# A hybrid decoder layer on eight cores: the block transposes of normalised rows moved from TensorE to the DMA engines

## The chip, the cores and the metric

The kernel runs on the 8 cores of one Trainium2 chip, each on its own share of the batch, with no traffic between cores. The metric is the device time of the slowest core in microseconds (us), the median of several executions. A profile is one more execution, with the instruction trace of every core.

## The reference, cut to what matters

```python
# per layer, alpha = 2 ** 0.25
x <- LN1(alpha*x + 0.5*SwiGLU_1(x))
x <- LN2(alpha*x + W_out[ attention group | HGRN2 group ](x @ W_in))
x <- LN3(alpha*x + 0.5*SwiGLU_2(x))
# x_prompt (16, 2048, 1024), x_sample (128, 8, 1024); D_FF = 2816
# attention: 8 heads of 64, 2 kv heads, window 128, ALiBi, one sink per head
# HGRN2: 4 heads, state 128 x 128, chunks of 64
```

The outputs are the rows, the HGRN2 states and the last 128 key and value rows. A matmul on TensorE contracts over the partitions, so the rows x (tokens on partitions) must be turned into blocks with the 1024 features on partitions before each projection: `xT[p, k, t] = x[t, 128 k + p]`. This case is about how that turning is done for the results of LN1 (x1) and of LN2 (x2).

## The kernel before, in words

A core has 4224 token rows: eight tiles (0 to 7) of 512 rows (four blocks m of 128) and tile 8, called SAMPLE, of one block. Every engine runs a program of its own, written out by hand in a fixed order (`pe_prog`, `act_prog`, `dve_prog`, `pool_prog`, `sp_prog`); events (`then_inc`, `wait_ge`) order them against each other. `full[b]` and `evac[b]` count fills and evacuations of PSUM bank b.

**Stages.** Stage A is SwiGLU_1 with LN1, the mixer follows (projection by W_in, attention, HGRN2, W_out, LN2), stage C is SwiGLU_2 with LN3. First, `phase1` runs stage A for tiles in GROUPS = (0, 1, SAMPLE), (2, 3), (4, 5), (6,), so that tiles of a group share the weight pieces. Then come the mixers of tiles 0 to 7. Each consists of `project(t)`, 22 chunks of 8 matmuls, and then 38 slots in which a dense stage runs (stage A of tile 7 in mixer 0, stage C of tile t-1 in mixer t) with the steps of attention and HGRN2 between its matmuls, and then W_out. The sample tile and the last stages C end the run.

**A unit** (`w13_unit`, line 484) is 16 matmuls of 512 columns, one half for the gate and one for the up part, in two neighbouring PSUM banks: banks 0 and 1 for an even unit, 2 and 3 for an odd one. ScalarE empties the gate bank (`silu`), VectorE the other (`hidden`). A weight piece of 1 MB serves two units of each tile of the group.

**Weights** pass through three buffers `wst`, filled by `ring(kind, tile, piece)` on SP's queue; each fill waits until the piece three before it has been consumed by TensorE. `load_ln` refills `lnbuf` (gains and offsets, two loads of 512 KB) once all rows of the stage before are normalised. SP issues all these, the row loads and stores and the copies of x1 in one order, so that whatever waits holds up all behind it. POOL converts the fp32 weights during the first stage and issues its own DMAs.

**Normalised rows.** VectorE normalises a block into `xres[:, m, :]` (fp32). It is cast to bf16 in the single buffer `xb`: by VectorE in phase 1 (`xb_copy`, line 1200), by ScalarE later (`cast`, line 835). TensorE turns xb by eight 128x128 transposes into PSUM bank 7 (`x_transpose`, line 472), and ScalarE copies the bank: x1 to a staging place and from there by SP to DRAM (`x1Td`, already turned) (`x1_copy`, `store_x1T`), x2 directly to `xTa`, the operand of stage C (`x2_copy`, line 830). The next cast into xb waits for the transposes of the row before. `load_x1T(t)` loads the turned x1 of a tile into `xTb`, the operand of `project(t)`, after the last chunk of the projection before.

In `project(t)` ScalarE's order is: cast of x2 row 0; then the evacuations of chunks 0, 1, 2, ..., with the copy of row m and the cast of row m+1 behind chunks 2, 6, 10 (and the last copy behind 14). Chunk i uses bank i mod 7. Chunks 0 to 3 are the forget gate, 4 to 7 the HGRN2 query, 8 to 11 the output gate, 12 to 15 the input, 16 and 17 value and key, 18 to 21 the attention query. Query and output gate are emptied by ScalarE (tanh into `sil`) and VectorE together.

At the end of a group of phase 1, `late_rows` normalises the last row behind VectorE's first `hidden` of the next group and casts it behind the second. SP's order there:

```python
ring(*nxt, pieces[3])      # waits until the next group's piece 0 is consumed
load_next(*rw[-2])         # waits for the cast of that row, loads its next x
load_next(*rw[-1])
```

Of the kernel before, what the change touches and what calls it, by code (L numbers as in the profile page):

```python
# [12 lines left out]
D = 1024  # L13
# [187 lines left out]
def emit(tab):  # L201
# [37 lines left out]
    x1Td = nc.dram_tensor("x1Td", [9, 128, 8, 512], BF16).ap()  # L239
# [110 lines left out]
    x1T_out, x1T_in = ev("x1T_out"), ev("x1T_in")  # L350
# [90 lines left out]
    def pe_prog(e):  # L441
# [24 lines left out]

        def x_transpose(which, ti, m):
            claim(7)
            ok = cast_ok(which, ti)
            e.wait_ge(ok.sem, ok.at(which, ti, m))  # L470
            for kc in range(8):
                ins = e.transpose(psT7[:, blk(kc)], xb[:, blk(kc)], identb[:])
            ins.then_inc(full[7].sem, full[7].up(which, ti, m))
# [135 lines left out]
        def wait_xTa(which, ti):  # L609
            b = 6 if which == "xT" else 7  # L610
            for m in range(NB_[ti]):
                e.wait_ge(evac[b].sem, evac[b].at(which, ti, m))

        def phase1(i):
            g = GROUPS[i]
            feats = rows(GROUPS[i + 1] if i + 1 < len(GROUPS) else (7,))
            for u, (ti, j) in enumerate(units(g)):
                if i == 0 and u == 2:
                    for ti_, m in rows(g[1:]):
                        feat_stage(ti_, m)  # L620
                if j == 0:
                    wait_xTa("xT", ti)
                w13_unit("A", ti, j)
                if i and u in (0, 3):
                    late_transpose(i - 1, u == 3)
            rw = rows(g)
            for r, (ti, m) in enumerate(rw):
# [4 lines left out]
                if r >= 2:  # L632
                    x_transpose("x1", *rw[r - 2])

        def late_transpose(i, second):

            x_transpose("x1", *rows(GROUPS[i])[-1 if second else -2])

        def project(t):

            e.wait_ge(x1T_in.sem, x1T_in.at(t))
            for i, (p, c) in enumerate(in_chunks(t)):
                in_chunk(t, p, c)
                if t and i in (2, 6, 10, 14):
                    x_transpose("x2", t - 1, i // 4)
                if t == 0 and i in (1, 3):
                    late_transpose(len(GROUPS) - 1, i == 3)
# [23 lines left out]
        def mixer(t):  # L671
# [7 lines left out]
            for n in range(NSLOT):  # L679
# [7 lines left out]
                if stg == "A" and n in (30, 34):  # L687
                    x_transpose("x1", d, (n - 30) // 4)
            for m in range(4):
                wout_unit(t, m)  # L690
                if stg == "A" and m in (0, 2):
                    x_transpose("x1", d, 2 + m // 2)

        def mixer_sample():
# [83 lines left out]
            x_transpose("x2", t, 0)  # L778
# [22 lines left out]
    def staging(ti):  # L801

        return xTa if ti == 7 else (qq, hT[:, 14:22, :], xTs)[group_of("A", ti).index(ti)]
# [6 lines left out]
    def act_prog(e):  # L810
        xb_before = [("x1", *rows(GROUPS[-1])[-1])]
# [7 lines left out]
        def x1_copy(ti, m):  # L819
            e.wait_ge(full[7].sem, full[7].at("x1", ti, m))  # L820
            if m == 0 and ti in PHASE1 and ti == group_of("A", ti)[0] != 0:
                e.wait_ge(x1T_out.sem, x1T_out.at(GROUPS[GROUPS.index(group_of("A", ti)) - 1][-1]))
            e.copy(out=staging(ti)[:, :, blk(m)], in_=psT7[:, :].rearrange("p (k t) -> p k t", k=8)).then_inc(
                evac[7].sem, evac[7].up("x1", ti, m))

        def x2_copy(t, m):
            e.wait_ge(full[7].sem, full[7].at("x2", t, m))
            if t == 0 and m == 0:
                e.wait_ge(x1T_out.sem, x1T_out.at(7))
            e.copy(out=xTa[:, :, blk(m)], in_=psT7[:, :].rearrange("p (k t) -> p k t", k=8)).then_inc(evac[7].sem, evac[7].up("x2", t, m))  # L830
# [43 lines left out]
        def in_evac(t, p, c):  # L874
# [12 lines left out]
            elif p == P_Q:  # L887
                if t == 0 and c == 0:
                    e.wait_ge(x1T_out.sem, x1T_out.at(PHASE1[-1]))
# [88 lines left out]
        def phase1(i):  # L978
            g = GROUPS[i]
            feats = rows(GROUPS[i + 1] if i + 1 < len(GROUPS) else (7,))  # L980
            for u, (ti, j) in enumerate(units(g)):
# [4 lines left out]
                if i and u in (0, 3):  # L986
                    late_copy(i - 1, u == 3)
# [3 lines left out]
            for r, (ti, m) in enumerate(rw):  # L991
                if r < len(feats):
                    xT_copy(*feats[r])
                if r >= 2:
                    x1_copy(*rw[r - 2])
                rstd("A", ti, m)

        def late_copy(i, second):
            x1_copy(*rows(GROUPS[i])[-1 if second else -2])

        def project(t):
# [3 lines left out]
            for i, (p, c) in enumerate(in_chunks(t)):  # L1005
# [4 lines left out]
                if t and i in (2, 6, 10, 14):  # L1010
                    x2_copy(t - 1, i // 4)
                    if i < 14:
                        cast("x2", t - 1, i // 4 + 1)
                if t == 0 and i in (1, 3):
                    late_copy(len(GROUPS) - 1, i == 3)
# [33 lines left out]
        def mixer(t):  # L1049
# [4 lines left out]
            for n in range(NSLOT + 1):  # L1054
# [6 lines left out]
                if stg == "A" and n in (31, 35):  # L1061
                    x1_copy(d, (n - 31) // 4)
# [3 lines left out]
            if stg == "A":  # L1066
                x1_copy(d, 2)
                cast("x1", d, 3)
                x1_copy(d, 3)

        def mixer_sample():
# [56 lines left out]
            x2_copy(t, 0)  # L1128
# [22 lines left out]
    def dve_prog(e):  # L1151
# [63 lines left out]
        def in_query(t, c):  # L1215
            b = IN_BANK[t, P_HQ, c]
            if t == 0 and c == 0:
                e.wait_ge(x1T_out.sem, x1T_out.at(PHASE1[-1]))
# [14 lines left out]
        def hidden(stg, ti, j):  # L1233
# [4 lines left out]
            if stg == "A" and j == 14 and ti == group_of(stg, ti)[0] != 0:  # L1238
                e.wait_ge(x1T_out.sem, x1T_out.at(GROUPS[GROUPS.index(group_of(stg, ti)) - 1][-1]))
# [383 lines left out]
    def sp_prog(e):  # L1623
# [19 lines left out]
        def store_x1T(ti):  # L1643
            N = NB_[ti] * 128
            e.wait_ge(evac[7].sem, evac[7].at("x1", ti, NB_[ti] - 1))
# [273 lines left out]
```

## Time and profile before

| | us |
|---|---|
| median of 3 executions | 2842.03 |
| lowest and highest | 2841.75 and 3053.63 |
| the profiled execution, its own time | 2811.74 |
| its span, slowest core (7) | 2810.2 |
| spans of the eight cores | 2795.4 to 2810.2 |
| mean granted TensorE clock of the cores | 0.959 to 0.963 |

The span goes from the first to the last instruction of a core. The profiled execution took 30 us less than the median of the timed ones, so differences are to be taken within one kind of figure. Times in rows count from the start of the span of core 7.

### The profile page before, as it was taken

To read this page: it belongs to the slowest core of one execution; us is meant where nothing else is said; L and a number is where in the kernel's file an instruction comes from. 1 tells how busy PE (TensorE), PEld (TensorE's weight loads), DVE (VectorE), ACT (ScalarE), POOL (GpSimd) and SP (SyncE) were. 2 spreads that over 40 slices of the span, in tenths; PEclk is the share of its full clock that TensorE was granted. 3 is DMA by queue.
4 is the path that set the end of the run, shared out by engine and by line. 5 is a ranking of instruction groups with operands and counts; after the bars stand their busy time and mean duration, and the time that the engine had idled before them with its cause. 6 is when DMAs were issued, how large, how long until landed. Compare 5 with 4: busy or idle time off the path is not lost.

```text
span 2810.2 us, 44974 instructions; the slowest of 8 cores (2795.4 to 2810.2 us)
## 1 busy us (share of the span) xinstructions
PE 2584.6 (92%) x14472; PEld 1250.0 (44%) x14472; DVE 1433.7 (51%) x2444; ACT 817.5 (29%) x1692; POOL 188.4 (7%) x334
## 2 busy tenths in 40 slices
PE   4999999999989999999999999999999999988236
PEld 2555444544434444444444444444444444443124
DVE  1335412511523557558567676585675665714442
ACT  2111211211111433433424315324343253211221
POOL 0000000000000001001010010010010100100000
PEclk9999999999999999999999999999999999999557
DMA  8996893792683533724425335334254253352424
GB/s 232 245 223 151 181 184 92 169 182 81 128 210 128 177 131 129 254 106 165 165 92 197 136 112 192 121 141 167 98 181 150 97 194 136 111 204 95 137 66 173
DMA packets 93502, 430.68 MB, mean 153 GB/s; under 512 B 12832, under 2 KB 31136, under 8 KB 58400
## 3 DMA queue, kind: packets, MB, share of 16 engines
q1 hardware_dynamic: 86272, 387.70, 40.6%
q0 software_dynamic: 7008, 40.11, 10.5%
q8 instruction: 128, 2.10, 0.3%
q14 instruction: 94, 0.77, 0.1%
HBM read 407.98 MB, written 87.56 MB: 176 GB/s over the span
## 4 chain that ended last, share of the span: by engine, by line
PE 82%; DMA 6%; issue 4%; DVE 4%; SPq 2%; ACT 1%; POOL 1%; DVEq 0%; POOLq 0%; ACTq 0%
PE ps L484 44%; PE ps L498 22%; PE ps L519 4%; DMA wst<-scr_win 3%; PE ps L511 3%; PE ps L605 1%; PE ps L536 1%; DVE xres L1187 1%; DMA mixT<-xin 1%; DVE st L1177 1%; DMA wst<-scr_w13a 1%; DMA wst<-scr_w13b 1%; PE ps L582 1%; PE ps L569 1%; PE ps L559 1%
## 5 line engine op out<-in xcount | busy, mean ns | idle before, releaser
L484 PE MATMUL ps<-xTa,wst 128*128 128x512 bf16 (+1 forms) x4928 | 1042.2, 370 | 34.8 <-DMA wst<-scr_w13a 12.7
L484 PEld LDWEIGHTS ps<-xTa,wst 128*128 128x128 bf16 x4928 | 464.0, 99 | 571.7 <-issue 65.6
L498 PE MATMUL ps<-Wbig,hT 128*128 128x512 bf16 x2332 | 517.2, 379 | 0.0
L498 PEld LDWEIGHTS ps<-Wbig,hT 128*128 128x128 bf16 x2332 | 222.9, 98 | 263.7 <-issue 6.8
L1240 DVE TENSOR_TENSOR hT<-sil,ps 128x512 bf16<-128x512 f32 (+1 forms) x132 | 81.9, 620 | 387.6 <-PE ps L484 374.9
L871 ACT ACTIVATE sil<-ps 128x512 f32<-128x512 f32 (+1 forms) x220 | 117.4, 533 | 537.4 <-PE ps L484 537.4
L1169 DVE SCALAR_TENSOR_TENSOR xres<-ps,xres 128x512 f32<-128x512 f32 x198 | 133.3, 687 | 224.0 <-PE ps L498 216.2
L484 PE MATMUL ps<-xTb,wst 128*128 128x512 bf16 x1056 | 235.0, 381 | 0.0
L1208 DVE SCALAR_TENSOR_TENSOR sil<-sil,ps 128x512 f32<-128x512 f32 x176 | 120.8, 686 | 221.3 <-ACT sil L848 220.0
L519 PE MATMUL ps<-xTb,wst 128*128 128x512 bf16 (+1 forms) x968 | 198.7, 363 | 8.7 <-DMA wst<-scr_win 5.4
L848 ACT ACTIVATE sil<-ps 128x512 f32<-128x512 f32 x176 | 105.1, 597 | 308.3 <-PE ps L484 308.2
L484 PEld LDWEIGHTS ps<-xTb,wst 128*128 128x128 bf16 x1056 | 103.7, 98 | 125.7 <-issue 2.2
L1212 DVE TENSOR_TENSOR hT<-sil,ps 128x512 bf16<-128x512 f32 x176 | 121.0, 687 | 57.2 <-PE ps L484 52.4
L1240 DVE TENSOR_TENSOR arena<-sil,ps 128x512 bf16<-128x512 f32 (+1 forms) x88 | 51.6, 587 | 179.8 <-PE ps L484 179.1
L511 PE MATMUL ps<-wst,xTb 128*128 128x512 bf16 x520 | 122.2, 390 | 21.5 <-DMA wst<-scr_win 16.6
L519 PEld LDWEIGHTS ps<-xTb,wst 128*128 128x128 bf16 x968 | 90.0, 100 | 104.1 <-issue 15.1
L1177 DVE BATCH_NORM_STATS2 st<-xres 128x6 f32<-128x512 f32 x198 | 126.3, 679 | 0.0
L498 PE MATMUL ps<-Wbig,arena 128*128 128x512 bf16 x572 | 125.6, 379 | 0.0
L605 PE MATMUL ps<-wst,mixT 128*128 128x512 bf16 x528 | 118.7, 386 | 1.0 <-ACT mixT L1125 1.0
L1282 DVE TENSOR_TENSOR arena<-arena,cst_sb 128x512 bf16<-128x512 f32 x124 | 80.1, 686 | 62.9 <-ACT arena L938 62.9
L1193 DVE SCALAR_TENSOR_TENSOR xres<-xres,rsD,lnbuf 128x1024 f32<-128x1024 f32 x66 | 84.8, 1284 | 23.0 <-DVE xres L1187 12.8
L1571 POOL TENSOR_SCALAR sm<-sm 128x1 f32<-128x1 f32 x33 | 7.7, 233 | 1249.7 <-ACT arena L964 1249.7
(179 smaller groups left out, 2305.2 us busy)
## 6 DMA issues: line engine op xcount, KB each, us to landing
wst<-scr_w13b SPq DMA_DIRECT2D x99, 1024.0 KB, 5.2
wst<-scr_win SPq DMA_DIRECT2D x54, 1024.0 KB, 7.0
wst<-scr_w13a SPq DMA_DIRECT2D x44, 1024.0 KB, 5.5
lnbuf<-lnp SPq DMA_DIRECT2D x38, 512.0 KB, 6.0
wst<-scr_wout SPq DMA_DIRECT2D x18, 1024.0 KB, 4.9
xres<-xin SPq DMA_DIRECT2D x33, 512.0 KB, 10.7
x1d<-xres SPq DMA_DIRECT2D x33, 512.0 KB, 6.0
xres<-x1d SPq DMA_DIRECT2D x33, 512.0 KB, 3.6
```

The source lines that it names most:

```text
L484: ins = e.matmul(ps[b][:, 0:N], lhsT=W[:, kc * 512 + u * 256 + c * 128:kc * 512 + u * 256 + (c + 1) * 128], rhs=x_[:, kc, 0:N], start=(kc ...
L498: ins = e.matmul(ps[b][:], lhsT=hT_of(stg, ti)[:, j, blk(m)], rhs=Wbig[:, j * 1024 + h * 512:j * 1024 + (h + 1) * 512], start=(j == 0), st ...
L511: ins = e.matmul(ps[b][:], lhsT=xTb[:, kc, blk(c)], rhs=W[:, kc * 512:(kc + 1) * 512], start=(kc == 0), stop=(kc == 7))
L519: ins = e.matmul(ps[b][:, 0:N], lhsT=W[:, kc * 512 + c * 128:kc * 512 + (c + 1) * 128], rhs=xTb[:, kc, 0:N], start=(kc == 0), stop=(kc == 7))
L605: ins = e.matmul(ps[b][:], lhsT=mixT[:, c, blk(m)], rhs=W[c // 4][:, (c % 4) * 1024 + hf * 512:(c % 4) * 1024 + (hf + 1) * 512], start=(c ...
L848: e.activation(out=sil[j % 2][:], in_=ps[b][:], func=AF.Tanh, scale=0.5).then_inc(tanh_ok.sem, tanh_ok.up("w13", ti, j))
L871: e.activation(out=sil[b // 2][:, 0:N], in_=ps[b][:, 0:N], func=AF.Silu).then_inc(evac[b].sem, evac[b].up("w13", stg, ti, j))
L1169: e.scalar_tensor_tensor(out=xres[:, m, h * 512:(h + 1) * 512], in0=ps[b][:], scalar=scale / ALPHA, in1=xres[:, m, h * 512:(h + 1) * 512], ...
L1177: ins = e.bn_stats(out=st6[:, 6 * h:6 * h + 6], in_=xres[:, m, h * 512:(h + 1) * 512])
L1208: e.scalar_tensor_tensor(out=s_, in0=s_, scalar=1.0, in1=ps[b][:], op0=ALU.add, op1=ALU.mult).then_inc(evac[b].sem, evac[b].up("w13", stg, ...
L1212: e.tensor_tensor(out=hT[:, j, :], in0=s_, in1=ps[b + 1][:], op=ALU.mult).then_inc(evac[b + 1].sem, evac[b + 1].up("w13", stg, ti, j))
L1240: e.tensor_tensor(out=hT_of(stg, ti)[:, j, 0:N], in0=sil[b // 2][:, 0:N], in1=ps[b][:, 0:N], op=ALU.mult).then_inc(evac[b].sem, evac[b].up ...
```

## The change

x1 no longer passes through TensorE: its cast row is stored as it is, in bf16, to a new DRAM tensor `x1b` (`store_x1`), and `load_x1T` turns it with a transposing DMA while loading. x2 is turned by a transposing DMA from xb in SBUF to xTa (`turn_x2`), one for each row, issued by SP. All `x_transpose`, `x1_copy`, `x2_copy`, `late_transpose`, `late_copy` and `store_x1T` go, and with them the waits for the staging places. The next cast into xb now waits until the row before has been stored (x1) or turned (x2): `xb_free`. The diff, cut to its core:

```diff
-    x1Td = nc.dram_tensor("x1Td", [9, 128, 8, 512], BF16).ap()
+    x1b = nc.dram_tensor("x1b", [NT, D], BF16).ap()
...
         def wait_xTa(which, ti):
             for m in range(NB_[ti]):
+                if which == "xT":
+                    e.wait_ge(evac[6].sem, evac[6].at("xT", ti, m))
+                else:
+                    e.wait_ge(x2T_in.sem, x2T_in.at(ti, m))
...
+    def xb_free(e, before):
+        which, ti, m = before[0]
+        if which == "x1":
+            e.wait_ge(x1b_out.sem, x1b_out.at(ti, m))
+        else:
+            e.wait_ge(x2T_in.sem, x2T_in.at(ti, m))
...
         def cast(which, ti, m):
             e.wait_ge(xr_ok.sem, xr_ok.at("A" if which == "x1" else "B", ti, m))
-            e.wait_ge(full[7].sem, full[7].at(*xb_before.pop()))
+            xb_free(e, xb_before or [("x1", *rows(GROUPS[-1])[-1])])
+            xb_before.clear()
             e.copy(out=xb[:], in_=xres[:, m, :]).then_inc(xba_ok.sem, xba_ok.up(which, ti, m))
...
         def xb_copy(which, ti, m):
-                e.wait_ge(full[7].sem, full[7].at(*xb_before.pop()))
+                xb_free(e, [xb_before.pop()])
...
+        def store_x1(ti, m):
+            ok = cast_ok("x1", ti)
+            r0 = ROW0[ti] + m * 128
+            e.wait_ge(ok.sem, ok.at("x1", ti, m))
+            e.dma_start(out=x1b[r0:r0 + 128, :], in_=xb[:]).then_inc(x1b_out.sem, x1b_out.dma(ti, m))
...
         def load_x1T(t):
             N = NB_[t] * 128
-            e.wait_ge(x1T_out.sem, x1T_out.at(group_of("A", t)[-1]))
+            e.wait_ge(x1b_out.sem, x1b_out.at(t, NB_[t] - 1))
...
-            e.dma_start(out=xTb[:, :, 0:N], in_=x1Td[t][:, :, 0:N]).then_inc(x1T_in.sem, x1T_in.dma(t))
+            e.dma_start_transpose(out=xTb[:, :, 0:N], in_=x1b[ROW0[t]:ROW0[t] + N, :]).then_inc(x1T_in.sem, x1T_in.dma(t))
+
+        def turn_x2(ti, m):
+            e.wait_ge(xba_ok.sem, xba_ok.at("x2", ti, m))
+            e.dma_start_transpose(out=xTa[:, :, blk(m)], in_=xb[:]).then_inc(x2T_in.sem, x2T_in.dma(ti, m))
...
         def mixer(t):
             stg, d = dense_of(t)
             for i in range(3 if t else 5, 6):
+                if t:
+                    turn_x2(t - 1, i - 3)
                 ring("I", t, IN[i])
...
+            if t:
+                turn_x2(t - 1, 3)
...
             def load_next(ti, m):
-                e.wait_ge(xb_ok.sem, xb_ok.at("x1", ti, m))
+                store_x1(ti, m)
                 load_row(xin, "A", next_user(ti, m), m)
...
         for i in range(3, 6):
+            turn_x2(7, i - 3)
             ring("I", SAMPLE, IN[i])
+        turn_x2(7, 3)
...
         load_ln(18)
+        turn_x2(SAMPLE, 0)
```

## Rows read from the trace of the kernel before

**Rows 1.** The page, part 1: busy time of each engine.

```profile
PE 2584.6 (92%) x14472; PEld 1250.0 (44%) x14472; DVE 1433.7 (51%) x2444; ACT 817.5 (29%) x1692; POOL 188.4 (7%) x334
```

**Rows 2.** Groups by line of the whole run: busy, mean ns, idle before, releaser.

```profile
L472 PE MATMUL ps<-identb,xb 128*128 128x128 bf16 x528 | 41.0, 222 | 9.5 <-ACT xb L835 9.5
...
L835 ACT CAST xb<-xres 128x1024 bf16<-128x1024 f32 x37 | 38.9, 1051 | 144.5 <-DVE xres L1193 139.7 <-PE ps L591 4.8
```

**Rows 3.** Order of time on TensorE, projection of tile 3: start, us, [idle before, releaser].

```profile
1493.40 5.34 PE L519 MATMUL ps<-xTb,wst 128*128 128x512 bf16 x24
1498.58 0.61 PE L472 MATMUL ps<-identb,xb 128*128 128x128 bf16 x8
1499.03 7.07 PE L519 MATMUL ps<-xTb,wst 128*128 128x512 bf16 x32
...
1517.22 5.34 PE L511 MATMUL ps<-wst,xTb 128*128 128x512 bf16 x24 [1.59 <-DMA wst<-scr_win]
...
1536.63 7.07 PE L484 MATMUL ps<-xTa,wst 128*128 128x512 bf16 x32 [1.03 <-ACT qq L890]
```

**Rows 4.** Order of time on ScalarE, same stretch.

```profile
1501.60 1.05 ACT L835 CAST xb<-xres 128x1024 bf16<-128x1024 f32 x1 [1.26 <-DVE xres L1193]
...
1515.88 0.61 ACT L856 ACTIVATE sil<-ps 128x512 f32<-128x512 f32 x1
...
1530.96 0.58 ACT L890 CAST qq<-ps 128x512 bf16<-128x512 f32 x1
...
1535.69 0.59 ACT L890 CAST qq<-ps 128x512 bf16<-128x512 f32 x1 [1.14 <-PE ps L519]
```

**Rows 5.** Order of time on SP's DMA queue, same stretch: start, us of issue.

```profile
1507.34 0.33 SPq L1629 DMA_DIRECT2D lnbuf<-lnp  x1
...
1508.30 7.78 SPq L1673 DMA_DIRECT2D wst<-scr_win  x3
```

**Rows 6.** DMA issues of 1508.2 to 1508.5: KB each, median us to landing.

```profile
wst<-scr_win SPq DMA_DIRECT2D x1, 1024.0 KB, 8.7
```

**Rows 7.** The page, part 6: DMA issues of the whole run.

```profile
lnbuf<-lnp SPq DMA_DIRECT2D x38, 512.0 KB, 6.0
...
y<-xres SPq DMA_DIRECT2D x33, 512.0 KB, 2.7
...
st_s<-xres SPq DMA_DIRECT2D x64, 64.0 KB, 1.6
```

**Rows 8.** Order of time on SP's DMA queue, start of the sample mixer.

```profile
2605.84 4.91 SPq L1725 DMA_DIRECT2D ck_s<-ck_in  x1
```

**Rows 9.** Order of time on TensorE after each group of the first stage.

```profile
326.29 7.07 PE L484 MATMUL ps<-xTa,wst 128*128 128x512 bf16 x32
...
561.36 7.07 PE L484 MATMUL ps<-xTa,wst 128*128 128x512 bf16 x32
...
814.40 15.97 PE L484 MATMUL ps<-xTa,wst 128*128 128x512 bf16 x66 [12.69 <-DMA wst<-scr_w13a]
...
936.68 10.48 PE L511 MATMUL ps<-wst,xTb 128*128 128x512 bf16 x40 [4.75 <-DVE qq L1220]
```

**Rows 10.** Order of time on SP's DMA queue, same places.

```profile
326.08 4.67 SPq L1673 DMA_DIRECT2D wst<-scr_w13a  x1
...
788.56 2.98 SPq L1673 DMA_DIRECT2D wst<-scr_w13a  x1
```

**Rows 11.** DMA issues of 326 to 327, 561 to 562.5 and 788 to 789.

```profile
wst<-scr_w13a SPq DMA_DIRECT2D x1, 1024.0 KB, 23.2
...
xres<-xin SPq DMA_DIRECT2D x1, 512.0 KB, 18.5
...
wst<-scr_w13a SPq DMA_DIRECT2D x1, 1024.0 KB, 25.6
```

**Rows 12.** Order of time on TensorE, first units of the last two tiles.

```profile
2475.96 4.26 PE L484 MATMUL ps<-xTa,wst 128*128 128x512 bf16 x19 [1.39 <-DMA wst<-scr_w13b]
...
2756.17 7.22 PE L484 MATMUL ps<-xTa,wst 128*128 128x128 bf16 x96 [1.46 <-ACT xTa L830]
```

More of the change, by code:

```diff
@@ L465, in feat_stage @@
             ins.then_inc(full[6].sem, full[6].up("xT", ti, m))
[L467 to L473, printed above, removed]
         def w13_unit(stg, ti, j):
@@ L609, in wait_xTa @@
         def wait_xTa(which, ti):
-            b = 6 if which == "xT" else 7
             for m in range(NB_[ti]):
-                e.wait_ge(evac[b].sem, evac[b].at(which, ti, m))
+                if which == "xT":
+                    e.wait_ge(evac[6].sem, evac[6].at(which, ti, m))
+                else:
+                    e.wait_ge(x2T_in.sem, x2T_in.at(ti, m))
         def phase1(i):
@@ L631, in phase1 @@
                     feat_stage(*feats[r])
[L632 to L637, printed above, removed]
         def project(t):
@@ L810, in act_prog @@
     def act_prog(e):
-        xb_before = [("x1", *rows(GROUPS[-1])[-1])]
+        xb_before = []
         sil_before = [[], []]
@@ L817, in xT_copy @@
                 evac[6].sem, evac[6].up("xT", ti, m))
[L819 to L830, printed above, removed]
         def cast(which, ti, m):
             e.wait_ge(xr_ok.sem, xr_ok.at("A" if which == "x1" else "B", ti, m))
-            e.wait_ge(full[7].sem, full[7].at(*xb_before.pop()))
+            xb_free(e, xb_before or [("x1", *rows(GROUPS[-1])[-1])])
+            xb_before.clear()
             e.copy(out=xb[:], in_=xres[:, m, :]).then_inc(xba_ok.sem, xba_ok.up(which, ti, m))
@@ L985, in phase1 @@
                 silu("A", ti, j)
-                if i and u in (0, 3):
-                    late_copy(i - 1, u == 3)
             if i == 0:
@@ L993, in phase1 @@
                     xT_copy(*feats[r])
-                if r >= 2:
-                    x1_copy(*rw[r - 2])
                 rstd("A", ti, m)
-        def late_copy(i, second):
-            x1_copy(*rows(GROUPS[i])[-1 if second else -2])
         def project(t):
@@ L1009, in project @@
                     in_evac(t, p, c)
[L1010 to L1015, printed above, removed]
+                if t and i in (2, 6, 10):
+                    cast("x2", t - 1, i // 4 + 1)
                 if (p, c) == (P_KV, 0) and (t % 4 == 3 or t == SAMPLE):
@@ L1127, in mixer_sample @@
             cast("x2", t, 0)
-            x2_copy(t, 0)
         def init():
@@ L1707, in mixer @@
                 if stg == "A":
-                    e.wait_ge(xba_ok.sem, xba_ok.at("x1", d, m))
+                    store_x1(d, m)
                 load_row(x1d, "B", t, m)
-            if t == 0:
-                store_x1T(7)
             if t % 4 == 3:
@@ L1763, in group @@
                 store_row(x1d, "A", ti, m)
-                if r >= 2 and r - 2 < len(rw) - 2 and rw[r - 2][1] == NB_[rw[r - 2][0]] - 1:
-                    store_x1T(rw[r - 2][0])
                 if r < len(rw) - 2:
```

32 lines of the change are left out of this document (1 added, 31 removed).

## The prediction, made before the changed kernel ran

> **What bounds the kernel now.** I read the page's busy shares first. TensorE is busy for 2584.6 of 2810.2 us and nothing else comes near it [rows 1], so time is won where TensorE does less or waits less, and lost where it waits more. The groups by line come next: they price what the change takes off TensorE. Then I read four timelines of one stretch, the projection of tile 3, since the eight mixers repeat it, and last the places where one group of the first stage ends and the next begins. There the reader should look not at who is busy, but at the order on SP's queue: which DMA is issued when, and how long it lies behind others before it lands.
>
> **What is taken off.** TensorE issued 528 transposes of 128x128, 8 for each of the 66 normalised rows, 41.0 us busy in all [rows 2]. Between 1498.58 and 1499.03 eight of them take 0.45 us of TensorE's order [rows 3]. The 33 rows of the first normalisation lie between matmuls that nothing else holds, so 33 x 0.45 = 14.9 us come off the path. The 33 of the second would give as much, but only where the projection is TensorE's to set, which the next part denies. The evacuations (about 1.0 us each on ScalarE) go too. At tile 0 the query's evacuation no longer waits until the staging buffer has been stored: TensorE waited 4.75 us for that [rows 9]. Now VectorE's last cast waits there for a store, but seven PSUM banks let TensorE run on, and I cost that wait at nothing; without that cover it is back at 4.75. Off: 19.7 us. The load of x1 and its store keep their bytes. The transposing load has 4096 runs of 256 bytes where the store before wrote long rows; priced below, it takes some 10.5 us of SP's time right after a projection, while three weight pieces, 32 matmuls or 7 us of TensorE each [rows 9], lie loaded. Nothing for it; if the cover fails, 8 x 10 us.
>
> **What is put in their place: one buffer, and a DMA in its loop.** xb is a single buffer. Before, a cast into it waited for TensorE's transposes of the row before, which take half a microsecond. Now the second stage's cast waits until turn_x2 of the row before has *landed*, and that DMA is issued by SP, in order, behind whatever SP put on the same queue. What queues behind the waiting cast is the whole of ScalarE's evacuation of the projection, for the cast stands in the middle of it.
>
> Price of one turn: the trace shows no transposing DMA. Nearest rows: a 64 KB transfer lands in 1.6 us and one of 512 KB in 2.7 [rows 7], which are the ends for a turn of 256 KB alone if it moves as a plain copy. Issue isn't free: ck_s<-ck_in has 16 x 120 rows of 512 bytes and holds SP for 4.91 us [rows 8], 2.56 ns for a row; a turn is 1024 runs of 128 elements if each block's row is one, so 2.6 us of issue (ends: 0.33 us, as a plain issue in rows 5, and 2.6). I take 2.6 for the issue and 1.6 from there to landing, 4.2 for a lone turn, since many short runs are what ck_in has. Behind other transfers I add its bytes: the two lnbuf loads and the weight piece, 2 MB issued from 1507.34, have landed by 1508.30 + 8.7 = 1517.0 [rows 5, 6], so 1 MB costs 4.8 us and a turn's 256 KB 1.2.
>
> The Trainium skill weighs against this choice from two sides. "VectorE: DVE Perf Modes", The three transpose paths, gives 1309 ns for one 128x128 block through the DMA's crossbar against 390 on TensorE, and its rules send a 128x128 transpose to TensorE where PSUM will do; eight blocks one after the other would be an estimate of 10.5 us for a turn. "Advanced Engine Details and Errata", X-Bar Transpose (TRN2), says that such DMAs are as fast as regular ones. No row of this trace shows which; the sum here goes by the plain rows, and the block-by-block reading is a rival below.
>
> Now step through tile 3's projection. Cast 0 is early. SP can't issue turn 0 before load_ln, which waits until all four rows are normalised and goes out at 1507.34 [rows 5]; turn 0 takes piece 4's place at 1508.30. The lnbuf loads land 6.0 us after issue [rows 7], 1513.3, so turn 0 lands at 1513.3 + 1.2 = 1514.5. Cast 1 began at 1501.60 before [rows 4]; now it ends at 1515.5. Turn 1 is issued until 1518.1 and lands 1.6 later, 1519.7 (the weight piece, moved back by turn 0, lands at 1518.2 and doesn't hold it longer). Cast 2 ends at 1520.8, turn 2 is issued until 1523.4 and lands at 1525.0, cast 3 ends at 1526.1. Before, ScalarE was past cast 3 at 1515.88 [rows 4]: 10.2 us late. What it had to do from there to the first query evacuation took 15.1 us, nearly without idle; less one evacuation of x2, 14.1: 1540.2. Four query casts of 0.5 us bring 1542.2, and TensorE, which waits for the last of them (it started at 1536.63, 1.03 us after idle of that sort [rows 3]), starts its stage at 1542.5, 5.9 us late. The wait for the weight piece at 1517.22 (1.59 us [rows 3]) goes into this. Tiles 1 to 7: 7 x 5.9 = 41 us. Tile 1 has four loads of Wbig more in SP's order, and I leave it at the same.
>
> The projection of the sample tile is short of weights already: its stage starts at 2475.96, on a wait for its first weight piece [rows 12]. That piece is now issued after turn 3, so the chain of three casts stands ahead of it with no work to hide it. I take 9 us (ends: 5.9 as above, and 12, the 10.2 and the last turn). At the end, one row: load_ln goes out when the cast starts and 1 MB of lnbuf lies ahead of the turn. Cast and load begin at about 2752.5; 6.0 + 1.2 after that and after its own issue the turn has landed, 2760, where TensorE started at 2756.17 [rows 12]: 4 us.
>
> **First stage.** store_x1 of the last row but one stands behind the weight piece that SP issues only when the next group's first piece has been used up. VectorE waits for it in late_rows, behind its second hidden unit; behind VectorE waits the third, and with it PSUM bank 1, so TensorE stops in the middle of the fifth unit (half a unit, 8 matmuls, is a quarter of the 32 that take 7 us [rows 9], 1.73 us).
> - Group 0 to 1: the fifth unit starts at 326.29 [rows 9]; stop at 328.0. The piece is issued at 326.08, lands 23.2 us later (POOL converts weights meanwhile), 349.3 [rows 10, 11]; the store behind it 1.2 later, and cast and hidden unit 0.7 each: 351.9. 23.9 us.
> - Group 1 to 2: stop at 561.36 + 1.73 = 563.1 [rows 9]. The row load issued there, 512 KB, took 18.5 us [rows 11], end 580.1; the lower end is half of that. I take 574 for the store's landing, 575.4 with the rest: 12 us (ends 8 and 18).
> - Group 2 to 3: the piece issued at 788.56 lands at 814.2 [rows 10, 11] and TensorE stood 12.69 us for it anyway [rows 9], but with units 5 and 6 done. Now it resumes at 816.8 with 1.5 units, 5.2 us, still to do: 2.4 + 5.2 = 7.6.
> Together 43.5 us. Between rows inside a group the store has 10 us until the next cast; nothing there.
>
> **Sum.** 41 + 9 + 4 + 43.5 - 19.7 = +78. The profiled execution took 2811.74 us, so 2890 by its own account; the median of the timed ones lies 30 us above it, and the same 78 on 2842.03 gives **2920 us**. A measurement of this kernel tells about 2%, 57 us, from no change.
>
> **The rivals.**
> - *The queue adds nothing (not slower).* A turn or store is issued in 0.33 us and lands 1.6 later whatever lies ahead of it. Then tile 3's casts end at 1511.3, 1514.3 and 1517.3, ScalarE is 1.4 us late and TensorE's pace rules again: 1.8 us less for each of seven projections, 12.6. The first group change still costs 6 us (issue of the piece until 330.75), the second 2. 8 - 19.7 - 12.6 = -24: 2818. It decides when landing behind 1 MB stays under the 1.73 us of a chunk times the few banks free. Against it: the 8.7, 18.5 and 23.2 us of rows 6 and 11 beside the 2.7 of a lone 512 KB [rows 7]. 0.12.
> - *A turn is twice as long*, 8 us: three waits of 4 more in eight projections, +96: 3016. 0.10.
> - *Blocks one after the other.* Eight blocks at the 1.6 us of the smallest transfer [rows 7] are 12.8 us a turn, 11.2 more in each of three waits: 34 x 8 = 270 more, 3190, and the load of x1 would outlast its cover. 0.12. This is what the skill's page on VectorE would make of it, at somewhat less.
> - *Faster:* turns land early, stores too, and the idle of ScalarE shrinks so that all 29.7 us and the staging waits come back, with more from the free queue: under 2785. 0.04.
> - My forecast: 0.62, between 2875 and 2965.
>
> So the range is 2840 to 3030: it leaves out the block-by-block case and most of the not-slower one. Slower by over 2% (above 2899): 0.10 + 0.12 + 0.55 of the forecast's 0.62 = 0.77; within 2%: 0.17; faster 0.06.
>
> **What would show it.** ScalarE's cast of line 835 idles on the DMA xTa<-xb, three times in a projection; turn 0 is issued right behind lnbuf; the issue of a turn lasts 2.6 us against 0.3. TensorE's stage after a projection starts some 6 us later than the projection's own length before. VectorE's cast of xb waits for x1b<-xb after each group, and TensorE stands still about 24, 12 and 20 us there. I'm wrong if turns land within 2 us behind a weight piece, if a turn is issued at a length that the rows of ck_in don't suggest, or if ScalarE has more slack in the projection than 15.1 us of near-continuous work leave it.

## The result, and the profile after

The changed kernel took 1.033 times the time of the one before (95% interval 1.018 to 1.048), some 93 us more. It is slower beyond doubt; whether by more than 2% the interval leaves open. The forecast was 2920 us for the timed executions, which came to between 2902 and 2940, and 2890 for the profiled one, which took 2902.13 us, against 2811.74 before: +90.4, where 78 had been forecast. (Some executions of either kernel ran with one die at a lower clock; all ratios here leave them out.)

The page of after, parts 1 and 3 to 6, in the order of the page:

```profile
span 2900.6 us, 43726 instructions; the slowest of 8 cores (2879.5 to 2900.6 us)
...
PE 2579.7 (89%) x13944; PEld 1226.7 (42%) x13944; DVE 1434.0 (49%) x2444; ACT 755.6 (26%) x1626; POOL 189.3 (7%) x334
...
DMA packets 162793, 439.27 MB, mean 151 GB/s; under 512 B 79952, under 2 KB 98256, under 8 KB 129744
...
PE 73%; DMA 10%; issue 6%; DVE 5%; ACT 2%; SPq 2%; POOL 1%; DVEq 0%; ACTq 0%; POOLq 0%
...
L503 PE MATMUL ps<-wst,xTb 128*128 128x512 bf16 x520 | 129.8, 413 | 41.2 <-ACT mixT L855 41.2
...
L804 ACT CAST xb<-xres 128x1024 bf16<-128x1024 f32 x37 | 38.7, 1046 | 291.4 <-DMA xTa<-xb 147.9
...
lnbuf<-lnp SPq DMA_DIRECT2D x38, 512.0 KB, 6.0
```

Against [rows 1], TensorE lost 528 instructions and 41.0 us of transposes [rows 2], yet its busy time fell by only 4.9 us. Part of the difference is clock: the same matmuls of the projection (L503 here, L511 before) now take 413 ns on the mean instead of 390, since TensorE stops more often and runs slower after a stop (below). The cast into xb idles 147.9 us on the turning DMA, where VectorE was nearly all that it waited for [rows 2]. In the chain that ended last DMAs now hold 10% of the span instead of 6%. The loads of lnbuf land as before, in 6.0 us [rows 7]; packets under 512 bytes are 79952, before they were 12832.

Two groups of waits carry the change (waits by releaser: us in total, times, longest):

```profile
ACT xb L804 <- DMA xTa<-xb: 147.9, 23, 16.5
...
DVE xb L1151 <- DMA x1b<-xb: 114.0, 13, 22.8
...
PE ps L503 <- ACT mixT L855: 41.2, 7, 6.7
...
PE ps L476 <- DVE arena L1187: 35.0, 2, 17.7
...
PE ps L476 <- DMA xTa<-xb: 15.2, 1, 15.2
```

**Tile 3's projection, after.** TensorE, then ScalarE's casts, then SP's queue (start, us, [idle before, releaser]):

```profile
1541.99 13.98 PE L511 MATMUL ps<-xTb,wst 128*128 128x512 bf16 x64
1555.81 3.62 PE L503 MATMUL ps<-wst,xTb 128*128 128x512 bf16 x16
1566.09 12.80 PE L503 MATMUL ps<-wst,xTb 128*128 128x512 bf16 x48 [6.67 <-ACT mixT L855]
...
1592.74 7.07 PE L476 MATMUL ps<-xTa,wst 128*128 128x512 bf16 x32 [1.07 <-ACT qq L857]
```

```profile
1544.70 1.05 ACT L804 CAST xb<-xres 128x1024 bf16<-128x1024 f32 x1 [14.85 <-DVE xres L1144]
...
1564.40 1.05 ACT L804 CAST xb<-xres 128x1024 bf16<-128x1024 f32 x1 [16.37 <-DMA xTa<-xb]
...
1574.66 1.05 ACT L804 CAST xb<-xres 128x1024 bf16<-128x1024 f32 x1 [1.52 <-DMA xTa<-xb]
```

```profile
1555.57 0.33 SPq L1576 DMA_DIRECT2D lnbuf<-lnp  x1
...
1556.47 1.87 SPq L1609 DMA_TRANSPOSE xTa<-xb  x1
...
1565.52 1.22 SPq L1609 DMA_TRANSPOSE xTa<-xb  x1
1566.90 0.45 SPq L1628 DMA_DIRECT2D wst<-scr_win  x1
...
1592.27 6.46 SPq L1604 DMA_TRANSPOSE xTb<-x1b  x1
```

Read them together. Cast 0 is done at 1545.75, but its turn goes out at 1556.47, behind load_ln; it lands 7.9 us later, and cast 1 starts at once. From there a cast, a turn and its landing follow each other. TensorE stops for 6.67 us since ScalarE, stuck at cast 1, hasn't emptied the banks. The projection, 43.2 us from first matmul to the stage's first unit before (1493.40 to 1536.63 [rows 3]), takes 50.8.

**Between groups of the first stage**, TensorE's order of time, which answers to [rows 9] (the last line is the projection of tile 0, with no wait where it had 4.75):

```profile
322.84 8.02 PE L476 MATMUL ps<-xTb,wst 128*128 128x512 bf16 x24 [3.83 <-DVE hT L1187]
330.70 1.89 PE L476 MATMUL ps<-xTa,wst 128*128 128x512 bf16 x8
350.30 7.94 PE L476 MATMUL ps<-xTa,wst 128*128 128x512 bf16 x24 [17.71 <-DVE arena L1187]
...
601.85 6.77 PE L476 MATMUL ps<-xTa,wst 128*128 128x512 bf16 x24 [17.29 <-DVE arena L1187]
...
825.84 10.86 PE L476 MATMUL ps<-xTa,wst 128*128 128x512 bf16 x40 [8.23 <-DVE xres L1120]
839.39 8.75 PE L476 MATMUL ps<-xTa,wst 128*128 128x512 bf16 x32 [2.69 <-DVE hT L1187]
857.03 13.22 PE L476 MATMUL ps<-xTa,wst 128*128 128x512 bf16 x52 [8.88 <-DVE hT L1187]
...
972.88 13.98 PE L503 MATMUL ps<-wst,xTb 128*128 128x512 bf16 x64
```

The stop comes where it was put: a quarter into the fifth unit (8 matmuls, then nothing). SP's queue shows why, and the landing of that store stands below it:

```profile
330.94 0.32 SPq L1628 DMA_DIRECT2D wst<-scr_w13a  x1
331.35 0.91 SPq L1595 DMA_DIRECT2D x1b<-xb  x1
```

```profile
x1b<-xb SPq DMA_DIRECT2D x1, 256.0 KB, 17.3
```

The 3.83 and 8.23 us stops come earlier, between the rows of a group and not behind its last one. VectorE's cast of a row stands waiting for the store of the row before, and what VectorE has to do for TensorE next comes late:

```profile
321.40 0.69 DVE L1151 CAST xb<-xres 128x1024 bf16<-128x1024 f32 x1 [8.71 <-DMA x1b<-xb]
...
824.40 0.69 DVE L1151 CAST xb<-xres 128x1024 bf16<-128x1024 f32 x1 [7.32 <-DMA x1b<-xb]
```

**A table by stage** makes the rest comparable. From here on a stage's length is the median of the eight cores of a profiled execution, as a difference to before, each tile or part by itself and then added:

| us | after | early stores | only x1 | x1, early stores | order | four x2 buffers | plain |
|---|---|---|---|---|---|---|---|
| first stage, to tile 0's projection | +42.5 | +8.9 | +45.2 | +12.3 | +46.2 | +46.1 | +46.0 |
| tile 0: projection and stage | -10.2 | -10.2 | -10.2 | -10.2 | -10.2 | -10.2 | -10.2 |
| projections of tiles 1 to 7 | +40.3 | +40.0 | -1.5 | +0.2 | +19.2 | +13.5 | +38.2 |
| their dense stages | +3.8 | +3.6 | 0 | 0 | +1.7 | 0 | +1.9 |
| sample tile's projection | +6.9 | +8.7 | +0.8 | +1.0 | +3.8 | +4.1 | +6.2 |
| last row | +4.5 | +3.6 | +0.4 | -0.3 | +4.3 | +4.3 | +3.6 |

### The profile page after: what moved, and what is told of

Its sections match the earlier page's. It is cut to its first block, busy times and chain, and to the rows that moved or that the text cites. A ratio compares the mean times of both kernels' runs of the same rounds, so it can differ in the third digit from the quotient of the medians.

```text
span 2900.6 us, 43726 instructions; the slowest of 8 cores (2879.5 to 2900.6 us)
## 1 busy us (share of the span) xinstructions
PE 2579.7 (89%) x13944; PEld 1226.7 (42%) x13944; DVE 1434.0 (49%) x2444; ACT 755.6 (26%) x1626; POOL 189.3 (7%) x334
## 2 busy tenths in 40 slices
DMA packets 162793, 439.27 MB, mean 151 GB/s; under 512 B 79952, under 2 KB 98256, under 8 KB 129744
## 3 DMA queue, kind: packets, MB, share of 16 engines
q1 hardware_dynamic: 155568, 396.36, 42.5%
q0 software_dynamic: 7008, 40.11, 10.5%
## 4 chain that ended last, share of the span: by engine, by line
PE 73%; DMA 10%; issue 6%; DVE 5%; ACT 2%; SPq 2%; POOL 1%; DVEq 0%; ACTq 0%; POOLq 0%
PE ps L476 43%; PE ps L490 19%; DMA xTa<-xb 4%; DMA x1b<-xb 3%; PE ps L511 2%; PE ps L503 2%; DVE xres L1138 2%; DVE st L1128 1%; PE ps L528 1%; DMA mixT<-xin 1%; DMA x1d<-xres 1%; DMA wst<-scr_w13b 1%; PE ps L574 1%; PE ps L561 1%; PE ps L551 1%
## 5 line engine op out<-in xcount | busy, mean ns | idle before, releaser
L476 PE MATMUL ps<-xTa,wst 128*128 128x512 bf16 (+1 forms) x4928 | 1055.0, 373 | 99.2 <-DVE arena L1187 35.0
L511 PE MATMUL ps<-xTb,wst 128*128 128x512 bf16 (+1 forms) x968 | 196.2, 364 | 22.0 <-ACT mixT L855 10.4
L503 PE MATMUL ps<-wst,xTb 128*128 128x512 bf16 x520 | 129.8, 413 | 41.2 <-ACT mixT L855 41.2
L511 PEld LDWEIGHTS ps<-xTb,wst 128*128 128x128 bf16 x968 | 92.3, 102 | 119.7 <-issue 26.0
L804 ACT CAST xb<-xres 128x1024 bf16<-128x1024 f32 x37 | 38.7, 1046 | 291.4 <-DMA xTa<-xb 147.9
L503 PEld LDWEIGHTS ps<-wst,xTb 128*128 128x128 bf16 x520 | 53.9, 105 | 115.0 <-issue 63.8
```

What stands on the lines that cost most here:

```text
L476: ins = e.matmul(ps[b][:, 0:N], lhsT=W[:, kc * 512 + u * 256 + c * 128:kc * 512 + u * 256 + (c + 1) * 128], rhs=x_[:, kc, 0:N], start=(kc ...
L503: ins = e.matmul(ps[b][:], lhsT=xTb[:, kc, blk(c)], rhs=W[:, kc * 512:(kc + 1) * 512], start=(kc == 0), stop=(kc == 7))
L511: ins = e.matmul(ps[b][:, 0:N], lhsT=W[:, kc * 512 + c * 128:kc * 512 + (c + 1) * 128], rhs=xTb[:, kc, 0:N], start=(kc == 0), stop=(kc == 7))
```

## The experiments

**Only the first stage's half** (e_x1). x2 is transposed on TensorE again, as before; x1 stays with the DMA engines.

```diff
                 in_chunk(t, p, c)
+                if t and i in (2, 6, 10, 14):
+                    x_transpose("x2", t - 1, i // 4)
...
+                    x2_copy(t - 1, i // 4)
...
-                if t:
-                    turn_x2(t - 1, i - 3)
```

> Only the first half of the change: x1 is stored as cast and turned while it is loaded, x2 is turned by TensorE as before. Theory (the two halves lose separately: some 40 us of span at the end of mixer 0 from the late stores, some 50 in the projections, the sample tile's and the last row): the first stage is as long as in the changed kernel, the projections are those of the kernel before (42 to 43.5 us, 48 for tile 1), the span about 2835 to 2850. Rival (the turning load of x1 right after a projection holds up the weight pieces): the dense stages of the mixers grow by 2 us or more each over 87.9, or the projections stay near 48.

Measured: ratio 1.011 (1.002 to 1.020). The table splits the cost cleanly: without the turns the projections, the sample tile's and the last row are back at the time before, and the first stage is untouched. So the transposing load of x1, which holds SP for 6.3 us (median) for each of the tiles, costs nothing, as forecast; what the x1 half costs is the store of x1b.

**The stores ahead of the weight piece** (e_store), with nothing else changed:

```diff
                 if r < len(rw) - 2:
                     load_next(ti, m)
+                else:
+                    store_x1(ti, m)
```

> At the end of each group of the first stage the stores of the last two cast rows go out right behind their row stores, ahead of the next weight piece; nothing else differs from the changed kernel. Theory (order on SP's queue): VectorE's cast no longer waits for a store behind a 1 MB piece, so the stretches after groups 0, 1 and 2, which grew by 26, 18 and 8 us, grow by at most 10, 2 and 2: a span about 38 us below the changed kernel's 2900.6. Rival (the DMA engines are simply full there, with POOL's conversions): the store lands as late as before and the span falls by less than 12 us. The projections stay as long as in the changed kernel under both (48 to 51 us).

Measured: ratio 1.021 (1.018 to 1.024). 33.6 of the first stage's 42.5 us go. Group 2's units are back at 152.2 us against 152.8 before, group 1's still take 167.2 (177.4 after), 14.4 more than before where at most 10 were expected. TensorE's order of time there, in this kernel, on a core where they took 176.5:

```profile
332.03 7.09 PE L476 MATMUL ps<-xTb,wst 128*128 128x512 bf16 x23 [6.40 <-DVE hT L1187]
338.95 1.89 PE L476 MATMUL ps<-xTa,wst 128*128 128x512 bf16 x8
346.27 6.80 PE L476 MATMUL ps<-xTa,wst 128*128 128x512 bf16 x24 [5.42 <-DVE arena L1187]
```

The order on the queue was most of the cost. The rest lies where POOL is still converting weights: a store that stands first is slow there too, 7.0 us to landing at the median of three.

**Both of these** (e_x1s): x1 by DMA with early stores, x2 on TensorE.

> The same with the stores of the last two cast rows of a group ahead of the weight piece: x1 by the DMA engines, x2 by TensorE, and no late store. Theory: the first stage loses its 38 us but for some 10 after group 0, and keeps what TensorE saves; the span comes to 2795 to 2812, the same as the kernel before within 0.7%. Rival: as for the first half alone, then it stays above 2820.

Measured: ratio 1.001 (0.996 to 1.006). The parts add up, and no time is won: the 14.9 us of transposes of x1 and the 7.6 us won at tile 0's projection pay for the stops that stay. (The profiled execution, 2823 us, lay above the 2795 to 2812 expected.)

**Turns 0 and 1 ahead of load_ln** (e_order):

```diff
-                if t:
-                    turn_x2(t - 1, i - 3)
+                if t and i == 5:
+                    turn_x2(t - 1, 2)
...
+            turn_x2(t, 0)
+            turn_x2(t, 1)
             load_ln(2 + 2 * t)
```

> Turns 0 and 1 of a tile's second normalisation are issued ahead of the reload of the gain and offset buffer, instead of behind it; turns 2 and 3 stay. Theory (a turn is slow because of its place in SP's order, 8.4 us of waiting to be issued and 4.8 behind the two loads, not because it turns): cast 1 waits for nothing, casts 2 and 3 wait 3 to 8 us together instead of the present 18 for all three, and a projection shortens from about 49 us to 44 or 45: 7 x 4 to 5 = 28 to 35 us off the changed kernel's span. Rival (a turn itself takes long, or holds the other DMAs up): cast 1 would still wait some us on it, and the projection stays within 1 us of the changed kernel's.

Measured: ratio 1.028 (1.014 to 1.042). The projections of tiles 1 to 7 cost 19.2 instead of 40.3, so moving the first two turns ahead of load_ln takes off half of it (21.1 us, where 28 to 35 were expected). The waits of L503's matmuls for weight pieces grow instead, to 31.2 us from 16.6 before: SP stands at turn 1 while the pieces behind it wait.

**Four cast buffers for x2** (e_four), in a part of hT that is free then, so that no cast waits for a turn:

```diff
+            if which == "x2" and ti != SAMPLE:
+                e.copy(out=xb_of(ti, m), in_=xres[:, m, :]).then_inc(xba_ok.sem, xba_ok.up(which, ti, m))
+                return
             xb_free(e, xb_before or [("x1", *rows(GROUPS[-1])[-1])])
```

> The casts of the second normalisation write four different buffers (free parts of hT), so no cast waits for the turn of the row before; the turns, their place on SP's queue and their number are the changed kernel's. Theory (the single buffer makes ScalarE wait, and ScalarE's lateness is the whole loss of the projections): a projection takes 41.5 to 43.5 us for tiles 2 to 7 (1.8 below the 43 of the kernel before where nothing else holds), so 45 to 55 us come off the changed kernel's span; the last row of the sample tile still costs its 4 us. Rival 1 (added load on the DMA queue delays the weight pieces): TensorE waits for the weight piece instead, and a projection stays above 46 us. Rival 2 (the turns land too late for the dense stage): the stage would start on a wait for the turned rows.

Measured: a single profile, without an interval; the median of its cores' spans is 2864 us, 23 below after, where 45 to 55 were expected. The projections cost 13.5; those of tiles 2 to 7 take 44.5 us each instead of the 41.5 to 43.5 expected, and the step that was missed is rival 1's wait. The wait that is left is another one (TensorE, tile 3, core 1):

```profile
1532.75 7.07 PE L511 MATMUL ps<-xTb,wst 128*128 128x512 bf16 x32 [0.34 <-DMA wst<-scr_win]
1539.65 7.07 PE L503 MATMUL ps<-wst,xTb 128*128 128x512 bf16 x32
1548.68 7.07 PE L503 MATMUL ps<-wst,xTb 128*128 128x512 bf16 x32 [1.96 <-DMA wst<-scr_win]
```

ScalarE is no longer late; the pieces are, since each stands behind a turn. Four buffers take 26.8 of the 40.3 us off the projections, and the earlier turns took 21.1: the two remedies overlap, so their parts can't be added as shares. Both together, buffers and another place for the turns, leave 3.7 (the kernel with everything together, below).

**A turn as a plain DMA** of the same 1024 runs of 256 bytes (e_plain). The transposition of x2 is left out.

```diff
-            e.dma_start_transpose(out=xTa[:, :, blk(m)], in_=xb[:]).then_inc(x2T_in.sem, x2T_in.dma(ti, m))
+            e.dma_start(out=xTa[:, :, blk(m)], in_=xb[:].rearrange("p (k t) -> p k t", k=8)).then_inc(x2T_in.sem, x2T_in.dma(ti, m))
```

> turn_x2 becomes a plain DMA of the same 1024 runs of 256 bytes: the transposition of the second normalisation's rows is left out, so the third feed-forward gets wrong operands; x1 is still turned while it is loaded. Theory (a turning DMA costs what a plain one of the same runs costs): issue 1.2 to 2.6 us, landing of a lone one 2.5 to 3.5 us, projections and span within 6 us of the changed kernel's. Rival (turning is dear in itself): landing falls by 1 us or more in the same place, and the span by 15 us or more.

Measured: ratio 1.032 (1.029 to 1.035), the same as after. The turns in the two kernels (all of a run, ns min/median/max, and their landings), after first:

```profile
L1609 SPq DMA_TRANSPOSE xTa<-xb x33: 1216/1217/2592, 1159.1 to 2839.5; - x33
...
DMA to landing us min/median/max: 3.0/4.4/7.9
```

```profile
L1609 SPq DMA_DIRECT2D xTa<-xb x33: 605/606/737, 1164.8 to 2840.7; - x33
...
DMA to landing us min/median/max: 3.0/5.5/7.6
```

Turning costs 0.6 us more of issue. Over the eight cores the median landings are 4.4 to 6.2 us turning and 4.0 to 5.5 plain, issue included, so it costs little or nothing beyond that issue.

**Turns on ScalarE's own queue** (e_actq): ScalarE issues each turn right after its cast, past everything in SP's order.

```diff
+            if which == "x2":
+                e.wait_ge(xba_ok.sem, xba_ok.at(which, ti, m))
+                e.wait_ge(x1T_in.sem, x1T_in.at(min(ti + 1, SAMPLE)))
+                e.dma_start_transpose(out=xTa[:, :, blk(m)], in_=xb[:]).then_inc(x2T_in.sem, x2T_in.dma(ti, m))
```

> The changed kernel with every turn of x2 issued by ScalarE on its own queue right behind the cast, with the one buffer xb kept (loads of x1 wait for the last turn and turns for the load of x1, so that the two queues never turn at once). Theory (SP's order is the cost of a turn): a turn waits for no load_ln and lies in no line behind lnbuf and weight pieces; it lands in 3 to 5 us, four issues of 1.2 us are added to ScalarE, and a projection takes 43 to 45.5 us, near the kernel with four buffers (44 to 45). Rival (the single buffer is enough to lose the time, wherever the turn is issued): still 47 us or more.

Measured: ratio 1.051 (1.041 to 1.062), slower than the change itself; the expectation missed (a projection of tiles 2 to 7 takes 53.9 us, not 43 to 45.5). A turn that has its own queue can land after 20 us (ScalarE, core 1, tile 3):

```profile
1578.19 1.67 ACTq L809 DMA_TRANSPOSE xTa<-xb  x1
1598.41 1.04 ACT L804 CAST xb<-xres 128x1024 bf16<-128x1024 f32 x1 [14.87 <-DMA xTa<-xb]
```

and these are the queues from 1578.2 to 1598.3 (q10 is ScalarE's, q1 SP's):

```profile
q1 hardware_dynamic: 685, 4.17, 77.9%
q10 hardware_dynamic: 1056, 0.26, 10.4%
```

In those 20 us the turn moved 0.26 MB in 1056 packets, SP's queue 4.17 MB in 685. It looks as if the two queues are served packet by packet, so that a small packet waits for a large one again and again. Two variants test that (in both the transposition of x2 is left out).

**The same queue, a plain DMA of 256-byte runs** (e_act256):

> Like the kernel whose turns ScalarE issues on a queue of its own, but each turn is a plain DMA of the same 1024 runs of 256 bytes (the transposition of the second stage's rows is left out). Theory (a queue of small packets gets one packet for every large one of SyncE's queue, so that 64 packets of 256 bytes on each DMA engine wait for up to 64 pieces of the weight traffic): the turn lands as late as the turning one, median 6 to 8 us with some of 20 to 30, projections 51 to 56 us where the changed kernel has 48 to 49, span 2920 to 2960. Rival (it is the turning transfer that disturbs or is disturbed when another queue runs beside it): landings of 3 to 6 us, projections under 49 us, span under 2900.

**The same queue, a plain DMA of 2 KB rows** (e_act2k), here as a difference to the kernel whose ScalarE issues the turns:

```diff
-                e.dma_start_transpose(out=xTa[:, :, blk(m)], in_=xb[:]).then_inc(x2T_in.sem, x2T_in.dma(ti, m))
+                e.dma_start(out=xTa[:, 2 * m:2 * m + 2, :].rearrange("p a t -> p (a t)"), in_=xb[:]).then_inc(x2T_in.sem, x2T_in.dma(ti, m))
```

> The same queue of ScalarE, but the plain DMA writes each row of the cast block as one run of 2 KB (128 packets instead of 1024; the transposition is left out). Theory (a packet for a packet between the queues): 8 packets on each DMA engine wait for 8 of the other queue, so the landing is 3 to 6 us at most, projections 43 to 46 us, span 2850 to 2890. Rival (a second queue is slow whatever its packets, or ScalarE's issuing costs the time): landings over 6 us with some over 20, projections over 50 us, span over 2920.

Measured, with the landings of the turns on each kernel's slowest core, 256-byte runs first:

```profile
DMA to landing us min/median/max: 2.9/6.5/30.8
```

```profile
DMA to landing us min/median/max: 2.3/5.1/10.4
```

The first has ratio 1.047 (1.041 to 1.053); the second a single profile of 2873.69 us without an interval. The projections of tiles 1 to 7 cost +87.8 us with turns on ScalarE's queue, +53.5 with plain 256-byte runs, +6.5 with 2 KB rows. The size of the packets decides, then: with the bytes, the queue and the engine kept, 128 rows instead of 1024 runs cap the landing at 10.4 us (the issue, 0.47 us against 0.60, hardly differs). Not all was foreseen: 10.4 is more than the 6 us expected at most, and with 256-byte runs tiles 2 to 7 took 48.5 us each, below the 51 to 56 expected, so a turning DMA on this queue costs 5.4 us a tile more than a plain one. ScalarE's issue explains part of it (1.33 us against 0.60, four to a tile, 2.9 us); the rest is open.

**Everything together** (e_best): four buffers for x1 (in qq) and for x2, early stores, turns behind all weight pieces of the projection, the last row's turn ahead of load_ln.

```diff
                 ring("I", t, IN[i])
...
+            if t:
+                for m in range(4):
+                    turn_x2(t - 1, m)
```

> Both halves of the change without its waits: each row of a tile has a buffer of its own for its cast (four, in qq during the first stage and in hT later), the last stores of a group go out ahead of the weight piece, the four turns of x2 are issued behind all weight pieces of the projection, and the last one ahead of load_ln. Theory (the whole loss is buffers and order, none of it the transposing DMA): first stage 153, 152 and 88 us after groups 0, 1 and 2 less what TensorE saves, projections of 41 to 43 us, last row within 2 us of the kernel before; the span comes to 2780 to 2795, 15 to 30 below the kernel before. Rival (the DMA engines pay for the additional traffic elsewhere): it ends at 2810 or above.

**Its first stage with x2 on TensorE** (e_hyb):

> The best of both: the first stage's x1 by the DMA engines with four buffers and the stores ahead of the weight pieces, as in the combined kernel (units of groups 1 and 2 at 151.9 us, 0.9 below before; group 2's rows 77.8 against 80.4, projection of tile 0 39 against 47.7), x2 on TensorE as in the kernel before (projections 42 to 44, sample tile 32 to 33). Theory (each half costs what its stage table says, and the two don't touch each other): against before -0.9 -0.9 -2.7 -2.6 +4 (the wait for a weight piece in group 3) -0.9 -8.5, and nothing later: about 12 us gained, with the sample tile's projection some 5 us better than the combined kernel's; span 2785 to 2800, ratio 0.990 to 0.997. Rival (the gains of the first stage wait again at the next weight pieces, since the DMA engines set the time there): ratio 1.000 or above.

Measured: e_best 0.997 (0.992 to 1.002), e_hyb 0.998 (0.996 to 1.000), neither to be told from before. Both fell short of their expectations: the profiled execution of e_best took 2807 us instead of 2780 to 2795, and e_hyb's ratio is above the 0.990 to 0.997 expected. In both the stops of groups 1 and 2 for a store are gone, and those between the rows of a group too: group 2's rows take 77.8 us (83.9 after, 84.5 with early stores alone). What took their place are waits for weight pieces: in group 3 the one that was there before, for 12.69 us [rows 9], grown, and in e_hyb a new one in group 1 (TensorE of e_hyb):

```profile
353.68 9.86 PE L485 MATMUL ps<-xTa,wst 128*128 128x512 bf16 x32 [4.27 <-DMA wst<-scr_w13a]
...
818.19 12.09 PE L485 MATMUL ps<-xTa,wst 128*128 128x512 bf16 x43 [21.08 <-DMA wst<-scr_w13a]
```

The first stage's program is the same in both, yet on most cores of e_best's profile group 1 has no such wait (its units take 151.9 us at the median, e_hyb's 157.1). Why is open, so one profile tells these few us poorly. By the stages of its profile e_hyb saves 11 us, by its ratio some 6. Its first stage is within half a microsecond of before: the gain there is waited off at the next piece of weights, as the rival said, and what stays is tile 0 (-10.2). e_best has -6.6 in the first stage and pays 3.7 in the projections, 2.1 in the dense stage of tile 1 and 5.4 in the sample tile's projection, where the weight pieces were short already.

## Why the prediction was right, and where it was off

The mechanism held in both halves: SP's order and the single buffer, not the transposition, set the cost. Some of its steps did not hold: the length of a turn's issue, the landing of the second late store, a term put at nothing inside the groups, and the clock, which was in no term. The total came near because they are small beside the rest. By its terms, with the eight-core medians (the table's column adds up to 88, the medians of the spans differ by 85):

- **Projections of tiles 1 to 7**, 41 forecast, 40.3 measured: 5.9 a tile forecast, 3.9 to 6.6 found. For tile 3, on each kernel's slowest core, the steps can be laid side by side; its projection began 48.6 us later than before, so 48.6 is taken off the times above. Turn 0 landed at 1515.8 (forecast 1514.5), cast 3 ended at 1527.1 (1526.1), the stage began at 1544.1 (1542.5). The size of a turn came out right by two errors against each other: issue 1.22 us instead of 2.6, but 3.0 us to landing at the least, issue included, and 4.4 at the median, where 4.2 was taken. That is luck, and one of the prediction's own signs of being wrong did appear, an issue that ck_in's rows don't suggest. The short runs do cost landing (2.9 us at the least against 2.3 for 2 KB rows, both plain on ScalarE's queue); they don't cost SP as ck_in's rows did.
- **Not in the sum:** 3.8 us in the dense stages behind them (+2.1 at tile 1, where the first 32 matmuls behind a 6.00 us stop took 8.80 us instead of 7.07). They are gone with four x2 buffers alone; with everything together tile 1's 2.1 is back.
- **Sample tile** 9 forecast, 6.9 measured; **last row** 4 and 4.5, with TensorE 15.19 us idle on the turn. The turn stood behind the 1 MB of load_ln; with the turn ahead of it (the kernel with everything together) the row costs 0.9.
- **First stage** is where the sum fails. Adding back the 0.45 us transposes in each part, the changes of group cost 25.5, 17.8 and 11.6 us, 54.9 together, where 23.9, 12 and 7.6 were forecast: the 43.5 is 11.4 short. Three steps failed.
  - "Between rows inside a group the store has 10 us until the next cast; nothing there." VectorE did wait there, 8.71 and 7.32 us at the casts shown above, and TensorE stood 3.83 us in group 0 to 1 and 8.23 us in group 2 to 3 for it (4.8 to 8.2 us over the cores). Of the 11.6 us, 6.1 lie between the rows and 5.4 in the units, where 7.6 were forecast. With four x1 buffers these waits are gone.
  - Group 1 to 2: the store's landing, taken in the middle of 8 and 18, when TensorE in fact stood for 17.29 us.
  - Group 0 to 1: TensorE idled less than forecast, 3.83 + 17.71 us on this core, but the clock came on top, a term that the sum didn't have: 24 matmuls that take 5.3 us [rows 3] took 8.02 and 7.94.
- **Taken off**, 19.7 forecast, 22.5 measured: 14.9 by the transposes, and 7.6 at tile 0's projection (-8.4 in all, 0.9 of it transposes) instead of 4.75. The wait that went had cost more than its idle time: the 40 matmuls behind it took 10.48 us [rows 9], where 40 at full clock take 8.80, so 6.4 of the 7.6 are found.

The clock can be read in the windows of core 5 around the first two stops (window, us; busy time of TensorE, of its weight loads, VectorE, ScalarE and POOL; granted clock, DMA share, GB/s):

```profile
322.00:331.00 9.00, 8.16 (x26) 3.16 (x27) 3.77 (x5) 1.20 (x2) 0.00 (x0) 0.65 0.66 121
331.00:350.20 19.20, 1.59 (x8) 0.50 (x6) 1.42 (x3) 0.00 (x0) 1.02 (x2) 0.61 0.90 203
350.30:358.20 7.90, 7.90 (x25) 3.11 (x26) 1.14 (x2) 1.20 (x2) 0.00 (x0) 0.66 0.96 117
358.20:365.00 6.80, 6.80 (x34) 3.05 (x32) 1.38 (x2) 1.20 (x2) 0.53 (x1) 1.00 0.86 159
```

In the window behind the 17.71 us stop the clock was 0.66 at the mean, between the levels of 1.2 and 2.4 GHz, and 1.00 in the next: 2.6 us more for the same 24 matmuls (they took 6.96 to 8.21 us over the eight cores). The store had released TensorE by then; this is paid on top of the stop. The window that holds the 3.83 us stop has a clock as low, 0.65.

Of the rivals, that a turn is twice as long and that it goes block after block are excluded by the landings. Eight blocks landed in 3.0 us, issue included. The Trainium skill ("VectorE: DVE Perf Modes", The three transpose paths) gives 1309 ns for a block by the crossbar; eight in a row would be an estimate of 10.5 us, and these rows disagree with that reading; no run here turned one block alone. The Trainium skill ("Advanced Engine Details and Errata", X-Bar Transpose (TRN2)) calls such DMAs as fast as regular ones; here the traces agree in the landing (4.4 and 5.5 us on the slowest cores), not in the issue (1.22 and 0.61 us). That the queue adds nothing is excluded by the store of 256 KB that landed after 17.3 us, where a transfer of 512 KB takes 2.7 [rows 7].

## What to carry to other kernels

When an on-chip step becomes a DMA, its price is its place in the issuing queue and the number of buffers behind it, far more than the turning itself: here the second stage's 33 turns were 14.9 us of TensorE's order, and by DMA they made the kernel some 55 us longer (40.3 + 3.8 + 6.9 + 4.5). Walk the queue's order at each place where the step is issued; put a store ahead of the bulk load that doesn't need to be first; have as many buffers as casts that come in one burst. Add to each forecast stop of TensorE the matmuls behind it at the lower clock, and don't expect a gain where the next wait is already for weights.

## What the runs showed of the hardware beyond that

A second queue is no way past a busy one if its packets are small: 256 KB in 256-byte runs beside the weight pieces took, turned, 20.1 us to land at tile 3 and up to 34.3 us elsewhere in that kernel, plain up to 33.5 us, and plain in 2 KB rows no more than 11.3 us on any core (2.3 at the least). On one queue with the weights the 256-byte runs, turned or plain, took at most 8.0 us on any core. The service packet by packet is inferred from these lengths and the counts of packets, not seen directly.

A DMA that turns 128x1024 elements of bf16 in SBUF holds SP for 1.22 us (median). One of 512x1024 from DRAM holds it for 6.2 to 9.5 us and lands after 8.4 to 11.6; the one of 128x1024 from DRAM, for the sample tile, took 1.84 and landed after 5.9. All this is on the slowest core.
